# A hidden-value round trip through DRAM, issued from GpSimd's queue or from SyncE's

## The edit

The five transfers of each chunk go from GpSimd's program to SyncE's. SyncE's loop over the weight pieces becomes a lane of the same script, and the script has new words, `send` and `fetch`, that say between which weight loads a chunk's send and its four fetches are issued. GpSimd has nothing left to do in the feed-forward stages. The transfers, their buffers and the events that they wait for are the same.

```diff
-def pool_hidden(k, plan, si, nxt, script):
-
-    f, g = (ffn_room if si.name != "ff2" else ff2_room)(k.m)["f"], si.g
-    n = f.n // 4
+def sync_send(k, f, g):
+
     for c in range(f.chunks):
         k.wait_ge("flip", g, c)
         if c >= 4:
             k.wait_ge("fetched", g, c - 4)
         k.e.dma_start(k.t["turned"][c % 4, :, 0:f.n], f.flipped[c % f.turns][:, :]).then_inc(*k.up(f"dma_send{c % 3}", ("sent", g, c), by=16))
+        yield
+
+
+def sync_fetch(k, f, g):
+
+    n = f.n // 4
+    for c in range(f.chunks):
         k.wait_ge("sent", g, c)
         for b in range(4):
             rows = k.t["turned"][c % 4, :, n * b:n * b + n].rearrange("(a i) r -> i a r", a=4)
             k.e.dma_start(f.raw[32 * b:32 * b + 32, c + 1, :].rearrange("i (a r) -> i a r", a=4), rows).then_inc(
                 *k.up(f"dma_fetch{c % 3}", *([("fetched", g, c)] if b == 3 else []), by=16))
+        yield
...
 FFN_SCRIPT = """
-W x1 W W W gate W flip W W W gate W flip W W turn W gate W flip W W turn W gate W flip W W turn W gate W flip
...
+W x1 W W W gate W flip send W W W fetch gate W flip send W W turn W fetch gate W flip send W W turn W fetch
...
 FFN_LAST_SCRIPT = """
-W x1 W W W W W W gate W flip gate W W W W flip turn W gate gate flip W W W turn flip W W W W W W gate flip
...
+W x1 W W W send W W W gate W flip gate fetch W send W W W flip turn W gate gate flip W send W fetch W fetch W
...
+def sync_hidden(k, plan, si, script):
+    f = (ffn_room if si.name != "ff2" else ff2_room)(k.m)["f"]
+    run(script, {"W": sync_pieces(k, plan, si), "send": sync_send(k, f, si.g), "fetch": sync_fetch(k, f, si.g)})
...
 FF2_SCRIPT = """
-W W x1 W W square flip W W W flip square W W W W turn W flip W W square W W W W flip W W W square W turn
-square W W flip square W W W W flip turn flip W turn W square W W W turn turn W W square W turn W flip W W W
...
+W W x1 W W square flip W W send W flip send fetch square W W W W turn W fetch flip W W square send W W W W
+fetch flip W W W square send fetch W turn square W W flip send square W fetch W send W W flip turn flip W
+fetch turn W send square W W W fetch turn turn W W square W turn W send flip fetch W W W norm W W W W turn W W
...
-POOL = {"ffn1": pool_hidden, "ffn2": pool_hidden, "gdn": pool_gdn, "ff2": pool_hidden}
+POOL = {"gdn": pool_gdn}
...
+def sync_pieces(k, plan, si):
+
+    own = plan.stage[si.g]
+    for p in own:
+        for _ in range(plan.steps(p) - 1):
+            yield
+        if p + RING < len(plan.pieces):
+            sync_piece(k, plan, p + RING)
+        if si.after and p == own[-5]:
+            sync_gains(k, si)
+        yield
...
-        own = plan.stage[si.g]
-        for p in own:
-            if p + RING < len(plan.pieces):
-                sync_piece(k, plan, p + RING)
-            if si.after and p == own[-5]:
-                sync_gains(k, si)
+        if si.name in ("ffn1", "ffn2", "ff2"):
+            sync_hidden(k, plan, si, SCRIPT[si.name](plan, si))
+        else:
+            for _ in sync_pieces(k, plan, si):
+                pass
```

More of the change, by code:

```diff
@@ L955 @@
 FFN_SCRIPT = """
-W x1 W W W gate W flip W W W gate W flip W W turn W gate W flip W W turn W gate W flip W W turn W gate W flip
-W W turn W gate W flip W W turn W gate W flip W W turn W gate W flip W W turn W gate W flip W W turn W gate W
-flip W W turn W gate W flip W W turn W W W W turn W out W W W W W W W W W W W W W next out out W W
+W x1 W W W gate W flip send W W W fetch gate W flip send W W turn W fetch gate W flip send W W turn W fetch
+gate W flip send W W turn W fetch gate W flip send W W turn W fetch gate W flip send W W turn W fetch gate W
+flip send W W turn W fetch gate W flip send W W turn W fetch gate W flip send W W turn W fetch gate W flip
+send W W turn W fetch gate W flip send W W turn W fetch W W W turn W out W W W W W W W W W W W W W next out
+out W W
 """
 FFN_LAST_SCRIPT = """
-W x1 W W W W W W gate W flip gate W W W W flip turn W gate gate flip W W W turn flip W W W W W W gate flip
-turn gate W turn W W W flip W gate W flip W W W turn W gate W W W flip W W turn W gate turn flip W W turn gate
-W W flip W norm gate flip W W turn W turn W W W W W W turn out W W W W W W W W W W out norm W W W next out W W
-norm
+W x1 W W W send W W W gate W flip gate fetch W send W W W flip turn W gate gate flip W send fetch W fetch W
+turn flip W W W W W send W gate flip send fetch fetch turn gate W turn W W W send flip W gate W send flip W W
+W turn W gate fetch W fetch W W flip W W send turn W gate turn flip send W fetch W turn send gate W send W
+flip W fetch norm gate fetch flip W W turn W turn W fetch W W W W W turn out W W W W W W W W W W out norm W W
+W next out W W norm
 """
@@ L1029 @@
 FF2_SCRIPT = """
-W W x1 W W square flip W W W flip square W W W W turn W flip W W square W W W W flip W W W square W turn
-square W W flip square W W W W flip turn flip W turn W square W W W turn turn W W square W turn W flip W W W
-norm W W W W turn W W W out W W W W W W W W W W W W out norm W W W next W out norm W
+W W x1 W W square flip W W send W flip send fetch square W W W W turn W fetch flip W W square send W W W W
+fetch flip W W W square send fetch W turn square W W flip send square W fetch W send W W flip turn flip W
+fetch turn W send square W W W fetch turn turn W W square W turn W send flip fetch W W W norm W W W W turn W W
+W out W W W W W W W W W W W W out norm W W W next W out norm W
 """
```

## The program it belongs to

```python
def swiglu(h, w_gu, w_down):                 # eight times, D_FF = 2816
    gate, up = jnp.split(h @ w_gu, 2, axis=-1)
    return (jax.nn.silu(gate) * up) @ w_down
...
x = x + 0.5 * swiglu(rmsnorm(x, ffn1_norm[i]), ffn1_w_gu[i], ffn1_w_down[i])
...
ff = jnp.square(jax.nn.relu(x @ w_ff1[l])) @ w_ff2[l]        # twice, D_FF_2 = 4096
```

## Where the time went without the edit

| what | value |
|---|---|
| median of 3 runs | 2981.7 us (2981.24 to 2987.71) |
| the profiled execution's own time, its span | 2981.7 us, 2979.6 us |
| granted TensorE clock, mean | 0.995 |
| PE busy | 2898.6 us (97%) |
| DVE, ACT, POOL busy | 1826.8, 1604.8, 403.3 us |
| ScalarE's high part of a piece, VectorE's low part, mean | 1872 ns, 2255 ns |
| SyncE's time waiting for PE to use pieces | 2346.2 + 280.3 us |
| mean DMA rate | 193 GB/s |
| queue of the hardware-issued transfers (SyncE): MB, share of 16 engines | 509.80, 54.3% |
| queue of the software-issued transfers (GpSimd): MB, share | 62.95, 6.9% |

### Profiler output for the unedited kernel

One profiled execution on the slowest core, in us unless ns is written; L12 is line 12 of the kernel. 1 busy time (PEld: TensorE's weight loads), 2 busy tenths in 40 slices (PEclk: granted clock), 3 DMA queues, 4 the chain that ended last, 5 costly groups with the idle time before them and its releaser, 6 DMA issues. The chain is left out here.

```text
span 2979.6 us, 36498 instructions
## 1 busy us (share of the span) xinstructions
PE 2898.6 (97%) x14562; PEld 2455.8 (82%) x14562; DVE 1826.8 (61%) x2206; ACT 1604.8 (54%) x2014; POOL 403.3 (14%) x624
## 2 busy tenths in 40 slices
PE   7999899999999999989999998999999999999998
PEld 6888788888988888868888888888888788888787
DVE  5658566565666556476556486556575655675655
ACT  5447764454454454465444476744475564466453
POOL 1204312112002112001202115021000020000020
PEclk9999999999999999999999999999999999999999
DMA  8754248677547767537768643276555597645684
GB/s 248 239 194 129 70 142 243 212 226 229 177 147 235 229 209 244 177 100 215 237 200 245 199 142 112 85 239 220 186 162 172 180 280 232 189 155 174 212 274 158
DMA packets 396394, 575.07 MB, mean 193 GB/s; under 512 B 19745, under 2 KB 248225, under 8 KB 396225
## 3 DMA queue, kind: packets, MB, share of 16 engines
q1 hardware_dynamic: 372544, 509.80, 54.3%
q0 software_dynamic: 23680, 62.95, 6.9%
HBM read 540.16 MB, written 32.51 MB: 192 GB/s over the span
## 5 line engine op out<-in xcount | busy, mean ns | idle before, releaser
L630 DVE TENSOR_TENSOR lo<-raw,hi 128x2048 fp32r<-128x2048 f32 (+1 forms) x479 | 1074.4, 2255 | 720.8 <-ACT hi L612 720.8
L612 ACT ACTIVATE hi<-raw 128x2048 fp32r<-128x2048 f32 (+2 forms) x489 | 912.4, 1872 | 717.0 <-DMA raw<-in_ffn_w_gu 296.0
L426 PE MATMUL ps<-hi,xh 128*128 128x512 f32 (+1 forms) x2208 | 864.1, 391 | 2.8 <-DVE xl L716 2.3
L428 PE MATMUL ps<-hi,xl 128*128 128x512 f32 (+1 forms) x2208 | 858.8, 389 | 0.0
L427 PE MATMUL ps<-lo,xh 128*128 128x512 f32 (+1 forms) x2208 | 858.6, 389 | 0.0
L426 PEld LDWEIGHTS ps<-hi,xh 128*128 128x128 f32 x2208 | 415.4, 188 | 88.1 <-DVE lo L630 3.4
L428 PEld LDWEIGHTS ps<-hi,xl 128*128 128x128 f32 x2208 | 415.2, 188 | 86.0
L427 PEld LDWEIGHTS ps<-lo,xh 128*128 128x128 f32 x2208 | 415.4, 188 | 83.5
L426 PE MATMUL ps<-hi,hhh 128*128 128x512 f32 x704 | 275.2, 391 | 0.0
L427 PE MATMUL ps<-lo,hhh 128*128 128x512 f32 x704 | 274.3, 390 | 0.0
L428 PE MATMUL ps<-hi,hhl 128*128 128x512 f32 x704 | 274.3, 390 | 0.0
(11 more groups left out here) (438 smaller groups left out, 3393.0 us busy)
## 6 DMA issues: line engine op xcount, KB each, us to landing
raw<-in_ffn_w_gu SPq DMA_DIRECT2D x352, 512.0 KB, 4.9
raw<-in_ffn_w_down SPq DMA_DIRECT2D x80, 1024.0 KB, 5.3
raw<-in_w_ff SPq DMA_DIRECT2D x64, 1024.0 KB, 6.1
raw<-in_w_in SPq DMA_DIRECT2D x60, 1024.0 KB, 5.2
raw<-in_gdn_w_in SPq DMA_DIRECT2D x32, 1024.0 KB, 5.8
turned<-hhf POOLq DMA_DIRECT2D x88, 256.0 KB, 5.3
hhr<-turned POOLq DMA_DIRECT2D x352, 64.0 KB, 4.3
raw<-in_sb_w_in SPq DMA_DIRECT2D x12, 1024.0 KB, 5.1
```

The lines of the kernel that those rows point to most:

```text
L426: e.matmul(o, a1, r1, start=kk == 0, stop=False)
L428: i = e.matmul(o, a2, r1, start=False, stop=kk == kts - 1)
L612: k.e.activation(k.m.hi[q % RING][:, 0:n], k.m.raw[q % RING][:, 0:n], ACT.Copy).then_inc(*k.up("act_piece_hi", ("hi", q)))
L630: k.e.tensor_tensor(m.lo[i][:, 0:n], m.raw[i][:, 0:n], m.hi[i][:, 0:n].bitcast(F32), ALU.subtract).then_inc(*k.up("dve_piece_lo", ("split" ...
```

## Timing with the edit

Run time went up by 0.87%.

The changed kernel took 3012.27 us (median of 4 runs, 3011.18 to 3013.51), the kernel before 2984.14 us (median of 4 runs, 2981.24 to 2987.71): a ratio of 1.0087, with a 95% interval of 1.0070 to 1.0103. It is slower by 28 us, outside the predicted range.

What follows compares the result with a forecast made beforehand. The prediction took the tensor engine to bound the kernel, hardest in the feed-forward stages. With 0.6 us gained and 0 to 2 us lost, it saw no change that can be told: 2981.5 us, between 2977 and 2990.

Steps and rivals of the forecast that it cites:

- nothing was to be gained: Feed-forward stages: TensorE waited only 0.6 us for turned hidden values, so a quicker trip returns at most about 0.6 us.
- about 12.7 us of slack: Weight loads start 21.8 us before their data are needed; landing and split take 9.1 us, leaving about 12.7 us.
- held by some tenths of a microsecond and at most about 5 us more: SyncE's weight loads wait tenths of a microsecond for the flip, about 5 us more for 256 KB transfers or their arrival.
- a fetch may land some 5 us late: Hidden values' fetch, behind a load in SyncE's queue, lands some 5 us later, harmless because they are needed much later.
- both holds together stay within the slack: Weight loads: the flip hold and the transfer hold together fit in about 12.7 us, so 0 to 2 us lost.
- The other side named in the prediction: SyncE blocks over 12.7 us, weights run dry, TensorE stalls 0.2 us in each of 104 chunks: 3002 us; slower's chance 0.20.

## Looking back

### Why the prediction was wrong

The main cause of the 28 us is the order of SyncE's program: its in-order waits for the round trip of the hidden values hold back the weight loads that follow them. Shown from both sides: with the same transfers in the same queue, but each send and fetch placed behind the weight load due at about the same time, the kernel took 2982.8 us against 2982.97 us before (ratio 0.9993, 0.9983 to 1.0004). With the transfers put back on GpSimd and only SyncE's waits kept, it took 3018.0 us (1.0109, 1.0085 to 1.0133), with practically all of the loss in the two squared-ReLU stages.

Point by point:

- *That nothing was to be gained, because TensorE hardly waited for the hidden values and nothing else waited for GpSimd: borne out.* The version with the later places is within 0.1% of the kernel before, at a GpSimd that is idle in these stages.
- *That the weight loads carry the risk, with about 12.7 us of slack: right in kind, 1.3 us too large.* In the first stage the lead of the splits over the matmuls was 11.4 us at its steady value.
- *That a load would be held by some tenths of a microsecond and at most about 5 us more: this step failed.* The prediction took the flip at the time at which it stood in the trace before, 5.3 us after the start of the chunk's last gate activation, as if that time were given by TensorE. But VectorE's program has the split of a weight piece right ahead of the flip, and that piece's load now stands in SyncE's program behind the previous send. So the delay feeds back: a late load makes a late split, a late flip, a late send and the next load later still. The loop send, load, high part, low part, flip takes 0.39 + 6.30 + 4.23 + 0.70 + 0.04 = 11.66 us, TensorE needs a chunk every 10.88 us. In the first stage the hold was 3.2 us at the first chunk that shows it and rose to 11.7 us eight chunks later, the lead of the splits fell from 11.4 to 0.1 us, and then TensorE waited. In the other six stages with this script the chunks came 11.3 to 11.8 us apart on average, and three of them were over before the delay cost anything. A sum of one chunk's costs against the slack could not show this; the period of the loop against the period of the consumer does. With send moved by one place in the seven SwiGLU stages that share a script, so that the loop spans two chunks, the chunks came 10.88 us apart again, and the kernel took 2999.9 us instead of 3012.3.
- *That a fetch may land some 5 us late, since the hidden values are needed much later still: this step failed too.* It holds for the first chunk of a SwiGLU stage, whose values were ready up to 87 us early, and not for the last: 4.6 to 6.3 us early in the SwiGLU stages before the change, and in the squared-ReLU stages TensorE started the moment they were there, in the first of them after a wait of 0.6 us. Of the 21.5 us for which TensorE waited after the change, 14.1 us were for the last chunk's hidden values and 7.4 us for split weights. The delay is the same one: late weight pieces stand ahead of the flips and of the splits of the hidden values in the programs of VectorE and ScalarE.
- *That both holds together stay within the slack: in the squared-ReLU stages this failed as well, and there lies most of the loss*, 18.8 of 29.7 us by the matmuls' starts. In the first of them SyncE waited 39.0 us for flips and 21.0 us for sends to land before it could issue the fetch. Loads left up to 11.7 us late, with several late ones in a row. Which of the two waits would have been enough by itself was not tried.
- *The other side named in the prediction, that SyncE blocks, the ring runs dry and TensorE stalls, 3002 us at a chance of 0.20*: this is what happened, but not for the reason given there. It needs no single block over the 12.7 us of slack that the prediction counted: SyncE's longest wait at a send was 10.9 us in SwiGLU and 12.1 us in squared ReLU. In the first SwiGLU stage the holds grow by about 1 us a chunk until the slack is used up.

The queue itself shows no share. With the waits alone and the transfers elsewhere, the chunks of the first SwiGLU stage came 11.4 us apart and the stage ended before its lead was gone; with the transfers in SyncE's program too it was 11.8 us, and the lead did not last. But the loads landed as fast: the first weight piece after a send, over the seven stages that share a script, took 6.37 us on average after the change and 6.43 us with the waits alone. What differs is the time from the end of the flip to the issue of that piece's load, 0.43 against 0.08 us, because SyncE issues the send first. So in these stages the moved transfers count through SyncE's program order once more; no run tried this 0.35 us alone. The DMA engines were no limit: after the change they stood still for two or three slices of 0.75 us in each of three chunks of the first stage. The Trainium skill, "DMA: Bandwidth & Descriptors", section "Issuing engines are not separate DMA queues", says that transfers run on the same 16 engines and interleave whichever engine starts them. The run with all transfers in SyncE's queue and the later places agrees (ratio 0.9993); what the issuing engine decides here is what has to be over before the next transfer may start.

About 22 us of the 29.7 are idle time of TensorE. The other 7.7 us are longer busy time, partly because its granted clock fell to 0.50 in four stretches at or right after its waits (3.4 us, and 6.8 us at the longest wait).

### What to carry to other kernels

When a transfer moves into the program of an engine that also issues prefetches, ask of each wait that comes with it whether the awaited event depends, through any engine's program order, on a load that now stands behind that wait. If it does, it is a loop: add up its period once (here 11.66 us) and compare it with the consumer's (10.88 us), since slack only says after how many rounds the loss begins. Take that slack for the last round as well as for a middle one: here the last chunk's values had 5 us or none, the first chunk's up to 87. Put such a wait behind the loads that fall due at the same time; in the seven stages that share a script one place was enough.

### What was not expected of the hardware

The same 256 KB send landed in 2.4 us (median) where it left SyncE's queue ahead of the weight loads, and in 5.3 us where it left right behind a 1 MB piece, the same 5.3 us as from GpSimd's queue before the change. And the held loads were fetched fast: in bursts of up to 415 GB/s (slices of 0.75 us) against a mean of 191 GB/s. About a third of the weight loads, 156 of the 484 that waited for TensorE before, no longer did, and the kernel lost 0.9%; how much the bursts saved is not shown.
